# Differential attention trunk: key norms applied once to finished score sums, bias set in first

### What is the reference?

```python
h = rmsnorm(x, norm_g) * (1.0 + scale) + shift          # scale, shift, gate = silu(c) @ ada_w + ada_b
q, k, v, gate = split(h @ w_in)                         # 8 heads, 2 maps each, dk = 128, dv = 256
s = einsum('bhmqd,bhmkd->bhmqk', q * dk**-0.5, k)
s = s - slopes * dist                                   # ALiBi
s = where(dist >= 0, s, -inf)
p = softmax(s)
attn = p[:, :, 0] - lam * p[:, :, 1]
o = rmsnorm(attn @ v, subln_g) * (1.0 - lam_init) * silu(gate)
out = rmsnorm(x + gate_ada * (o @ w_out), final_g)      # x: 1024 x 2048
```

### What does the change do?

All eight units use raw x. The bias, multiplied on GpSimd by the inverse of each key's norm factor, is the first summand of unit 0, where VectorE now takes the tiles; the mask (now -1e33, 128 x 128) is added on each tile's diagonal. In the last unit ScalarE copies the running sums into PSUM, TensorE accumulates on top of them, and VectorE multiplies by the norms and takes the maximum in one instruction; the maximum is negated in a small one. The norms and their inverses are stored to DRAM by ScalarE's queue and loaded back as two rows spread over all partitions; the diagonal matrix and its products go. Gate steps, biased maps, exponentials and inversions are shared out over the units in another way; slices of the x columns are scaled two at a time; the low part of the first x columns has another place; the first load for the output gate comes later.

```diff
-G_COUNT = (9, 8, 7, 8, 10, 7, 7, 8)
+G_COUNT = (5, 6, 8, 8, 9, 10, 10, 8)
-RAW_UNITS = 6
-RAW_K = 2 * RAW_UNITS
-BIASED_IN = ((0, 1, 2, 3), (4, 5), (6, 7))
-EXP_IN = ((0, 1), (2, 3, 4), (5, 6, 7))
-INVERTED_IN = ((), (0, 1), (2, 3))
-COMBINED_IN = ((), (), (0,), (1,), (2, 3))
+BIASED_IN = ((0, 1), (2, 3), (4, 5), (6, 7))
+EXP_IN = ((0,), (1, 2, 3), (4, 5), (6, 7))
+INVERTED_IN = ((), (0, 1), (), (2, 3))
+COMBINED_IN = ((), (), (0,), (1,), (2,), (3,))
-SPREAD_AT = (8, 10)
-DIAG_AT = 6
+STATS_OUT_AT, STATS_IN_AT = 6, 11
...
+    key_stats = nc.dram_tensor("key_stats", [2, NKT, P], F32, kind="Internal").ap()
...
             sp.wait_ge(mod_dotted, KSTEPS)
+            sp.wait_ge(hq_full_ready, KT)
+            sp.dma_start(bias[:], alibi_in[:, 0:S]).then_inc(alibi_loaded, 16)
+            sp.dma_start(mask[:], alibi_in[:, S:S + P]).then_inc(alibi_loaded, 16)
             sp.dma_start(ahead[:], ahead_in).then_inc(ahead_loaded, 16)
...
-            def take_rstd_row(half):
-                act.wait_ge(rstd_ps, half + 1)
-                nc.scalar.activation(rstd_row[:, half * BANK:(half + 1) * BANK], bank(psB, 3), ACT.Copy).then_inc(rstd_row_ready, 1)
+            def store_key_stats():
+                act.wait_ge(key_root_ready, 1)
+                act.dma_start(key_stats.rearrange("s m p -> p s m"), key_stat[:], allow_slow_non_contiguous=True).then_inc(key_stats_stored, 16)
+
+            def load_key_rows():
+                act.wait_ge(key_stats_stored, 16)
+                act.dma_start(rstd_row[:], key_stats[0].rearrange("m p -> (m p)").unsqueeze(0).broadcast_to((P, S))).then_inc(rstd_row_loaded, 16)
+                act.dma_start(std_row[:], key_stats[1].rearrange("m p -> (m p)").unsqueeze(0).broadcast_to((P, S))).then_inc(std_row_loaded, 16)
...
-            def copy_scores(i):
-
-                act.wait_ge(sc_ps, i + 1)
-                if i == 0:
-                    act.wait_ge(d_ps, MAPS)
-                width = P * (JB_ORDER[i] + 1)
-                nc.scalar.activation(tile_sc(JB_ORDER[i]), tile_ps(i, width), ACT.Copy).then_inc(sc_copied, 1)
...
+            def set_scores(place):
+
+                jb = LAST[place]
+                act.wait_ge(sc_taken, tile_before(jb) + 1)
+                if place == 1:
+                    act.wait_ge(sc_taken, LAST0)
+                else:
+                    act.wait_ge(sc_topped, place - 1)
+                nc.scalar.activation(tile_ps(LAST0 + place, P * (jb + 1)), tile_sc(jb), ACT.Copy).then_inc(sc_set, 1)
...
             for place in range(DRAIN):
+                if place + 1 < len(LAST):
+                    set_scores(place + 1)
...
+                if 1 <= place < 5:
+                    scale_xc(0, range(2 * place - 2, 2 * place))
-                if place == 4:
+                if place == 5:
                     split_xc_hi(0)
...
 def add_scores(i):
+                dve.wait_ge(sc_ps, i + 1)
                 if u == 0:
-                    return
...
-                elif u == RAW_UNITS:
-                    bias_scores(j)
-                    dve.wait_ge(sc_rescaled, 8 + j + 1)
...
+                    dve.wait_ge(bias_ready, 1)
+                    if i == 0:
+                        dve.wait_ge(d_ps, MAPS)
+                    so_far = bias[:, 0:width].rearrange("p (n c) -> p n c", n=len(chunks_of(width)))
+                else:
+                    dve.wait_ge(sc_taken if u > 1 else sc_masked, i - 7)
+                    so_far = tile
+                nc.vector.tensor_tensor(tile, ps, so_far, ALU.add).then_inc(sc_taken, 1)
+                if u == 0:
+                    dve.wait_ge(sc_taken, i + 1)
+                    diagonal = flat_sc(jb)[:, P * jb:P * (jb + 1)]
+                    nc.vector.tensor_tensor(diagonal, diagonal, mask[:], ALU.add).then_inc(sc_masked, 1)
...
 def finish_scores(place):
...
+                if place == 0:
+                    dve.wait_ge(sc_taken, tile_before(jb) + 1)
+                    nc.vector.tensor_tensor(tile, ps, tile, ALU.add).then_inc(sc_taken, 1)
+                    dve.wait_ge(sc_taken, LAST0 + 1)
+                nc.vector.tensor_tensor_reduce(out=tile, in0=ps if place else tile, in1=norms, scale=1.0, scalar=-3.0e38, op0=ALU.mult, op1=ALU.max,
+                                               accum_out=top).then_inc(sc_topped, 1)
+                dve.wait_ge(sc_topped, place + 1)
+                nc.vector.tensor_scalar(top, top, -1.0, None, ALU.mult).then_inc(sc_rescaled, 1)
...
-            def make_diag():
-                dve.wait_ge(key_rstd_ready, 2)
-                dve.wait_ge(ident_loaded, 16)
-                for m in range(NKT):
-                    last = nc.vector.tensor_scalar(diag[:, m, :], ident[:], key_rstd[:, m:m + 1], None, ALU.mult)
-                last.then_inc(diag_ready, 1)
...
-            def scale_h(k):
-                if k == RAW_K:
-                    pool.wait_ge(rstd_row_ready, 2)
-                pool.wait_ge(xs_loaded[xs_slot(k)], 16 * xs_use(k))
-                nc.gpsimd.tensor_tensor(xs_of(k)[:], xs_of(k)[:], rstd_row[:], ALU.mult).then_inc(h_scaled, 1)
...
+            pool.wait_ge(key_rstd_ready, 2)
+            nc.gpsimd.tensor_tensor(key_stat[:, 1, :], key_ssq[:], key_rstd, ALU.mult).then_inc(key_root_ready, 1)
+            pool.wait_ge(alibi_loaded, 32)
+            pool.wait_ge(std_row_loaded, 16)
+            nc.gpsimd.tensor_tensor(bias[:], bias[:], std_row[:], ALU.mult).then_inc(bias_ready, 1)
...
 def scores(i, jb):
-                elif 2 <= i < 10:
-                    pe.wait_ge(sc_copied, i - 1)
-                elif i >= 10:
-                    pe.wait_ge(sc_taken, i - 9)
+                elif i > LAST0:
+                    pe.wait_ge(sc_set, i - LAST0)
+                elif i >= 2:
+                    pe.wait_ge(sc_taken, i - 1)
...
-            def spread_rstd(half):
-
-                if half == 0:
-                    pe.wait_ge(diag_ready, 1)
-                else:
-                    pe.wait_ge(rstd_row_ready, 1)
-                nc.tensor.matmul(bank(psB, 3), ones[:], diag[:, 4 * half:4 * half + 4, :].rearrange("p m t -> p (m t)"), start=True, stop=True).then_inc(rstd_ps, 1)
```

More of the change, by code:

```diff
@@ L36 @@
 MASKED = -1.0e37
+MASKED_RAW = -1.0e33
 BANK = 512
@@ L135, in build_program @@
     final_in = dram("final_in", [1, D])
-    alibi_in = dram("alibi_in", [P, S])
+    alibi_in = dram("alibi_in", [P, S + P])
     ahead_in = dram("ahead_in", [P, S])
@@ L169, in build_program @@
     key_ssq = at("key_ssq", 3.125, [P, NKT])
-    key_rstd = at("key_rstd", 3.1875, [P, NKT])
+    key_stat = at("key_stat", 3.1875, [P, 2, NKT])
+    key_rstd = key_stat[:, 0, :]
     o_ssq = at("o_ssq", 3.25, [P, H])
@@ L182, in build_program @@
     one_less_lam = at("one_less_lam", 3.65625, [P, 1])
-    alibi = at("alibi", 4, [P, S])
+    bias = at("bias", 4, [P, S])
+    mask = at("mask", 1, [P, P])
     rstd_row = at("rstd_row", 8, [P, S])
@@ L203, in build_program @@
     sq_sum = at("x_square_sum", 162, [P, S])
-    diag = at("rstd_diag", 162, [P, NKT, P])
+    std_row = at("std_row", 162, [P, S])
     ahead = at("keys_ahead", 60, [P, S])
@@ L224, in build_program @@
     xc = [[at(f"x_cols_{v}{i}", 4 + 64 * i + 4 * j, [P, NKT, P], F32R) for j, v in enumerate(("hi", "lo"))] for i in range(2)]
+    xc_lo_first = at("x_cols_lo_first", 120, [P, NKT, P], F32R)
     tT = [[at(f"tT_{v}{i}", 98 + 8 * i + 4 * j, [P, H, P], F32R) for j, v in enumerate(("hi", "lo"))] for i in range(2)]
@@ L278, in build_program @@
     sq_ready, sq_added, key_ssq_ps = sem("sq_ready"), sem("sq_added"), sem("key_ssq_ps")
-    key_ssq_ready, key_rstd_ready, diag_ready, rstd_ps, rstd_row_ready = sem("key_ssq_ready"), sem("key_rstd_ready"), sem("diag_ready"), sem("rstd_ps"), sem("rstd_row_ready")
+    key_root_ready, key_ssq_ready, key_rstd_ready, key_stats_stored, rstd_row_loaded, std_row_loaded = sem("key_root_ready"), sem("key_ssq_ready"), sem("key_rstd_ready"), sem("key_stats_stored"), sem("rstd_row_loaded"), sem("std_row_loaded")
     q_by_act, q_by_dve, qT_ps, qT_by_act, qT_by_dve = sem("q_by_act"), sem("q_by_dve"), sem("qT_ps"), sem("qT_by_act"), sem("qT_by_dve")
@@ L285, in build_program @@
     qt_ps, qt_hi_ready, qt_lo_ready = sem("qt_ps"), sem("qt_hi_ready"), sem("qt_lo_ready")
-    h_scaled, h_hi_ready, h_lo_ready = sem("h_scaled"), sem("h_hi_ready"), sem("h_lo_ready")
-    sc_ps, sc_copied, sc_taken, sc_rescaled = sem("sc_ps"), sem("sc_copied"), sem("sc_taken"), sem("sc_rescaled")
+    bias_ready, h_hi_ready, h_lo_ready = sem("bias_ready"), sem("h_hi_ready"), sem("h_lo_ready")
+    sc_masked, sc_set, sc_topped, sc_ps, sc_taken, sc_rescaled = sem("sc_masked"), sem("sc_set"), sem("sc_topped"), sem("sc_ps"), sem("sc_taken"), sem("sc_rescaled")
     wg_hi_ready, wg_lo_ready, g_step, gate_copied, silu_ready = sem("wg_hi_ready"), sem("wg_lo_ready"), sem("g_step"), sem("gate_copied"), sem("silu_ready")
@@ L365, in xs_of, with xc_part @@
         return xs_first if k == 1 else xs_ring[xs_slot(k)]
```

(99 more changed lines are left out.)

10 lines of the change are left out of this document (removed).

### What does the profiler show before the change?

The page is one execution under the profiler, slowest core; times in us unless marked ns, Lnnn a source line. Parts: engine busy times, 40 slices in busy tenths (PEclk is TensorE's granted clock), DMA queues, the critical chain, the costliest instruction groups (busy, mean ns, idle before and its releaser), DMA issues.

```text
span 678.1 us, 8990 instructions; the slowest of 8 cores (671.2 to 678.1 us)
## 1 busy us (share of the span) xinstructions
PE 643.6 (95%) x3344; PEld 544.1 (80%) x3344; DVE 548.6 (81%) x651; ACT 397.8 (59%) x585; POOL 79.8 (12%) x68
## 2 busy tenths in 40 slices
PE   5999999999999999899999998999999999999994
PEld 2888788888877667788899887888999999997882
DVE  3889898999997786588868999875568887787985
ACT  3444446344556544657644442368997788777862
POOL 1422224910010000000001410000000000022000
PEclk9999999999999999999999989999999999999997
DMA  7999999999869663667465542447949999937992
GB/s 232 335 340 325 337 287 303 319 336 308 280 197 286 195 175 111 225 192 214 133 208 176 172 171 76 173 156 233 336 175 284 332 330 353 322 150 281 298 337 76
DMA packets 41229, 165.62 MB, mean 244 GB/s; under 512 B 4961, under 2 KB 5089, under 8 KB 30561
## 3 DMA queue, kind: packets, MB, share of 16 engines
q1 hardware_dynamic: 41042, 164.79, 75.1%
q10 hardware_dynamic: 144, 0.26, 0.1%
HBM read 163.98 MB, written 1.05 MB: 243 GB/s over the span
## 4 chain that ended last, share of the span: by engine, by line
PE 51%; DVE 25%; DMA 12%; ACT 5%; issue 5%; SPq 1%; POOL 0%; DVEq 0%; POOLq 0%; ACTq 0%
PE psA L1563 15%; DMA ada<-ada_T 8%; PE psA L1498 8%; PE psB L1631 7%; PE psA L1417 5%; PE psA L1435 4%; PE psB L1417 4%; DVE ada L1129 4%; PE psB L1526 3%; DVE wg_lo L963 2%; DMA wg_raw<-w_g 2%; DVE hT_lo L979 2%; DMA wv_raw<-w_vo 2%; DVE scores L1069 2%; PE psB L1480 2%
## 5 line engine op out<-in xcount | busy, mean ns | idle before, releaser
L711 ACT ACTIVATE wg_hi<-wg_raw 128x512 fp32r<-128x512 f32 x64 | 39.7, 627 | 77.6 <-PE psB L1526 57.9
L1129 DVE SCALAR_TENSOR_TENSOR ada<-ada,c_row 128x2048 f32<-128x2048 f32 x32 | 73.1, 2286 | 10.9 <-ACT c_row L782 7.1
L1563 PE MATMUL psA<-attn_T_lo,x_cols_hi 128*128 128x512 f32 x192 | 66.3, 345 | 0.0
L1563 PE MATMUL psA<-attn_T_hi,x_cols_lo 128*128 128x512 f32 x192 | 66.2, 345 | 0.0
L1563 PE MATMUL psA<-attn_T_hi,x_cols_hi 128*128 128x512 f32 x192 | 65.6, 342 | 0.3 <-DVE attn_T_lo L963 0.3
L1498 PE MATMUL psA<-hT_hi,q_tilde_hi 128*128 128x384 f32 (+5 forms) x192 | 58.2, 357 | 7.6 <-DVE scores L1069 6.8
L963 DVE TENSOR_TENSOR wg_lo<-wg_raw,wg_hi 128x512 fp32r<-128x512 f32 x64 | 51.2, 803 | 16.0 <-ACT wg_hi L711 15.4
L652 ACT ACTIVATE wkd_hi<-wkd_raw 128x512 fp32r<-128x512 f32 x32 | 20.2, 632 | 73.4 <-PE psB L1417 44.8
L1498 PE MATMUL psA<-hT_lo,q_tilde_hi 128*128 128x384 f32 (+5 forms) x192 | 55.9, 345 | 0.0
L1498 PE MATMUL psA<-hT_hi,q_tilde_lo 128*128 128x384 f32 (+5 forms) x192 | 55.4, 343 | 0.0
L1417 PE MATMUL psA<-hT_hi,wkd_hi 128*128 128x512 f32 x128 | 41.0, 402 | 7.9 <-DVE hT_lo L979 7.9
(11 more groups left out here) (190 smaller groups left out, 1679.9 us busy)
## 6 DMA issues: line engine op xcount, KB each, us to landing
ada<-ada_T SPq DMA_DIRECT2D x32, 1024.0 KB, 15.1
wv_raw<-w_vo SPq DMA_DIRECT2D x32, 1024.0 KB, 8.4
wq_raw<-w_q SPq DMA_DIRECT2D x32, 512.0 KB, 6.4
wg_raw<-w_g SPq DMA_DIRECT2D x64, 256.0 KB, 3.6
ada_gate<-ada_T SPq DMA_DIRECT2D x16, 1024.0 KB, 8.0
xT<-x_T SPq DMA_DIRECT2D x16, 512.0 KB, 15.2
wkd_raw<-w_kd SPq DMA_DIRECT2D x32, 256.0 KB, 13.0
wk<-w_k SPq DMA_DIRECT2D x16, 512.0 KB, 6.2
```

What stands on the lines that cost most here:

```text
L711: nc.scalar.activation(wg[e % WG_SPLITS][0][:], wg_raw[e % WG_SLOTS][:], ACT.Copy).then_inc(wg_hi_ready, 1)
L1129: nc.vector.scalar_tensor_tensor(out=ada[n % 4][:], in0=ada[n % 4][:], scalar=1.0, in1=c_row[:], op0=ALU.mult, op1=ALU.mult, accum_out=mod ...
L1563: last = nc.tensor.matmul(psA[:, to + P * jb0:to + P * (4 * half + 4)], xc[d % 2][a][:, kt, :], aT[b][:, attn_row(4 * half, kt), jb0 % 4:4 ...
```

### What were the times without the change?

| | us |
|---|---|
| time, median of 3 (lowest, highest) | 681.75 (681.34, 682.34) |
| profiled execution, its own time | 679.93 |
| its span, slowest of 8 cores | 678.1 (671.2 to 678.1) |
| PE busy | 643.6 (95%) |
| DVE busy | 548.6 (81%) |
| ACT busy | 397.8 (59%) |
| POOL busy | 79.8 (12%) |
| granted TensorE clock, by core | 0.992 to 0.996 |

### What did the forecast say?

TensorE was taken to bound the score stage, VectorE close behind, with DMA engines 98% busy in the query stage. 681.75 us less 5 (scores) plus 1.3 (query) gave about 678 us, range 671.5 to 687.

### Did it help?

The kernel now needs 3.0% more time.

The changed kernel took 703.27 us (median of 5, 702.39 to 704.77) against 682.24 us (median of 5, 681.34 to 685.18) for the kernel before: a ratio of 1.0302, 95% interval 1.0276 to 1.0329. It is 21 us slower, where 678 us was forecast. The profiled execution of it took 704.23 us, with a span of 702.4 us on its slowest core, core 4.

The account below looks back on a forecast made before the run.

Parts of the forecast that it names:

- the price of the store: Query stage: 2048 pieces of 4 bytes, with ScalarE's queue waiting; with 1.5 MB more of loads put at 3.3 us.
- The sum: Whole kernel: 681.75 us, less 5 us in the score stage, plus 1.3 us in the query stage, about 678 us.
- the spreading products that go: Query stage: two matmul pairs on TensorE, 2.0 us together, are removed.
- The prediction's rival: Query stage: store over 10 us, ScalarE stops splitting weights, TensorE dry 8 us or more, 685 us; slower put at 0.31.
- The rows loaded back: Query stage: two norm rows and the early bias, 1.5 MB more, 5 us of transfer, partly hidden by loads held ahead.
- The score stage: TensorE bound with VectorE close behind; fewer waits and a better clock, less new waits, gain 5 us.
- TensorE's waits for VectorE's additions: Score stage, units 5 and 6, unit 4 hit too: 6.8 us of waits in all, 5.5 us expected back.
- the clock: Score stage: granted clock of 0.93 in unit 5; 1 us expected back.
- new waits: Score stage: 1.5 us lost in unit 0 and at the first tiles of the last unit.

### Why was the prediction wrong?

**The main cause.** The time rose from 682.2 to 703.3 us since the norms go to DRAM in 2048 pieces of 4 bytes in the middle of the query stage, and since ScalarE, which must split the weights of the next query step, waits in order for that store. It landed 36.8 to 40.7 us after its issue; ScalarE stood 32.5 us for it on the slowest core, TensorE had no work for 31.7 us in one piece, and the query stage, which makes the queries from their weights, grew from 71.2 to 102.2 us. Three measurements back it. With the same bytes in 128 pieces of 64 bytes the store landed in 7 to 8 us and the spans of the cores were 667 to 674 us, against 696 to 702. With both rows made by diagonal matrices and products, as the one row was before, and the rest of the change kept, the kernel took 673.2 us, 0.85% under the kernel before (95% interval of the ratio 0.9887 to 0.9943). And the store with ScalarE's wait, put alone into the kernel before, brought it to 703.2 us with a query stage of 88.4 to 95.7 us. That is most of the 31 us lost there and not all; the store landed some 7 us sooner than in the change, and why stays open.

**The step that failed: the price of the store.** The sum had 3.3 us for store, row loads and early bias together, 1.3 us net of the spreading products that go. The profile of before could not give the store's price, as it had no scattered store to DRAM; the sum should then have carried it as the largest unknown. The prediction's rival, a landing after more than 10 us with ScalarE stopped behind it, had the mechanism and was put at 8 us and 685 us, so it too had the size wrong. The trace after gives the slack that neither worked out: on core 4 ScalarE began to stand 8.0 us after the store's issue (205.0 to 213.0 us), and TensorE ran dry 3.2 us later (216.2). The store landed 39.6 us after its issue, 28.4 us past that slack, and splitting the next weights took 3.3 us more before TensorE had work: that is the 31.7 us. By these figures a landing of 10 us would have cost TensorE nothing, and the rival's 8 us would have needed one of about 16 us, an estimate.

**What the store costs beside the wait.** This was not in the sum at all. With ScalarE's wait moved from step 11 of the query stage to step 20, the kernel took 684 to 687 us: the standing still was worth 16 to 19 us, and the late weight loads most of the rest. With two such stores and no wait at all the kernel before took 695.8 us; behind the first, on one core, the DMA engines moved 45 and 35 GB/s in two stretches of 4 us, where the kernel before moved 263 and 331. The Trainium skill, page "DMA: Bandwidth & Descriptors", section "Queues, rings and completion order", states that each DMA engine takes turns between the queues it has work for, and that the increment of a semaphore lands only after every earlier write of that engine, also those of other queues. The trace agrees with the turns as far as it goes: the same store landed after 10.5 to 18.0 us with the DMA engines nearly idle and after 25.0 to 36.4 us among weight loads, and by the DMA records the added time lies ahead of the pieces' starts. On core 4 of the kernel after the pieces start between 12 and 39 us after the issue, and the landing comes 0.6 us behind the start of the last. So a wait of the increment behind that last start is at most a small part here. Why the pieces start so late, turn by turn, no run tells.

**The rows loaded back.** 1 MB in two loads was put, with the bias, at 5 us of transfer, partly hidden. With the store in 64-byte pieces the query stage was 72.6 to 76.5 us, that is 1.4 to 5.3 us over before though 2.0 us of products had gone. So with a quick store the three together took 3.4 to 7.3 us where 3.3 were put: from right to 2.2 times too small. With the rows made by products instead, 0.8 us more of waits were left in the stage, so the early bias load costs little.

**The score stage: right in kind, too small.** The forecast was 5 us back: 5.5 us of TensorE's waits for VectorE's additions in the units where norms and bias had been applied, 1 us by the clock, less 1.5 us of new waits. Measured on the slowest core: 198.5 us before, 189.2 after, 9.3 us. TensorE's idle time in the stage fell from 9.8 (198.5 - 188.7) to 3.9 us (189.2 - 185.3), and its busy time by 3.5 us for the same matmuls.

- The waits that were to go did: four of them, 5.7 us in all (2.3, 0.8, 1.5 and 1.2 us, from 388 to 435 us), have no counterpart after.
- New waits came and were larger than put, but elsewhere. Unit 0, with 8 us more of VectorE work and five gate steps instead of nine, has 1.2 us of them in its 20.1 us. Units 2 to 4, into which gate steps had moved, have 2.7 us where they had 1.1. The last unit, with the sums set into PSUM by ScalarE, has none: TensorE is busy 26.0 of its 26 us.
- Not in the sum at all: TensorE's waits in unit 0 of the kernel before for the low parts of gate weights and queries, 2.4 us, are gone.
- The clock was worth more than 1 us. In the kernel before, the three slowest cores in this stage (0, 5 and 7) ran for 3.4 us at a granted clock of 0.50, on core 0 right behind the wait of 2.3 us at 391 us; at half speed that loses 1.7 us. No core does so after. The other 1.8 us of busy time aren't accounted for.

So the forecast of 5 us was right in kind and too small: one term was missing and the clock's was too small, while new waits larger than put took part of that back. Had the store been quick, the measured parts, 682 less 9 and plus 3 (the middle of the 1.4 to 5.3 above), would give some 676 us, an estimate; the forecast of 678 was near that, for a kernel that was not the one built.

### What carries over to other kernels?

A small transfer is priced by how it is cut and by who waits for it, not by its bytes: 8 KB in 4-byte pieces took longer to land (39.6 us) than the loads of 256 KB to 1 MB around it, and its 64-byte form took a fifth of that. A wait on such a round trip doesn't belong in the in-order queue of an engine that feeds the busiest one; with slack of a few microseconds in front of it, ask what the time is if the landing takes ten times the guess. Measure that slack in the profile: here 11 us of landing were free, and every microsecond beyond was TensorE's. Where the profile has no row for an operation that feeds the busiest engine, let the range cover a price many times the guess.

### What did the runs show of the hardware that was not expected?

- With the DMA engines idle the 4-byte pieces start early, and the time lies behind them. In the DMA records of the kernel before with two stores, on core 3, all 2048 pieces of the second store had started 2.3 us after its issue at 257.9 us, each with 7 to 9 ns in its record, and the landing came at 268.4 us, with the DMA engines at 0.01 and 0.00 busy from 260 us on. So most of this landing is time that no busy share shows: from the last piece's start to the landing, 8.2 to 14.3 us over the cores. The Trainium skill, page "DMA: Bandwidth & Descriptors", section "Anatomy of one DMA — SWDGE (gpsimd) path", says of DMAs that GpSimd issues that the completion, not the setup, makes most of their fixed cost, most of all where the target is HBM, and puts that cost at about 2 us. This store is issued by ScalarE; the trace has the same kind of cost and four times the size or more.
- Among weight loads it is the other way round. The first piece starts 2 to 12 us after the end of the issue, the last 24 to 39 us after it, and the landing comes 0.3 to 1.4 us behind the last piece (4.6 us once) on the 40 cores of the five runs with 4-byte pieces. In the kernel after, seven of the eight cores had no load in flight any more at the landing, which came 0.1 to 0.5 us behind that of the last load. That the store ends only when the loads run out isn't shown, as in other runs it also landed with up to four in flight.
- The store slows its neighbours far more than its busy share tells. Between 208 and 216 us the 4 KB pieces of the weight loads took 0.22 us each in the mean on core 0 of the kernel before, 0.75 us on core 4 of the kernel after, and 1.7 us on core 3 of the kernel before with the store and the wait added.
- Halving the pieces from 2048 to 1024 took the landing from 27.4 to 34.0 us only to 24.9 to 31.1.
- TensorE, after some 30 us without work, ran at a granted clock of 0.50 for about 4 us more once it had work again (248 to 252 us). In the kernel before, 2.3 us without work were followed by 3.4 us at 0.50 on core 0 (from 391 us).
